# Level products of a gated linear attention on 32-key column tiles, the scaled keys on VectorE, and the last output tile in two pieces

### Which function is being tuned?

```python
def hgrn2_mixer(q, f_logit, i, g, lb, o_gain):
    ...
    bc = jnp.cumsum(to_chunks(logf, HG_DK), axis=3)
    causal = jnp.tril(jnp.ones((HG_CHUNK, HG_CHUNK), dtype=bool))[:, :, None]
    def step(state, xs):
        qt, kt, vt, bt = xs
        inter = jnp.einsum('bhtc,bhcv->bhtv', qt * jnp.exp(bt), state)
        diff = bt[:, :, :, None, :] - bt[:, :, None, :, :]
        decay = jnp.exp(jnp.where(causal, diff, -jnp.inf))
        scores = jnp.einsum('bhtc,bhsc,bhtsc->bhts', qt, kt, decay)
        intra = jnp.einsum('bhts,bhsv->bhtv', scores, vt)
        ...
def second_block(...):
    ...
        hp = rms_norm_2(x, norm_ple_g[layer])
        x = x + jax.nn.sigmoid(hp @ w_ple_gate[layer]) * (p[layer] @ w_ple_proj[layer])
    return x
```

### What does the change do?

Level products are made on tiles of 32 keys: the result goes to 32 partitions of the bank at the keys' own place, with only the queries of those 32 tokens (16 of them, 32 in the last level); in the first level (m = 32) the 32 keys of the first half of each 64 meet the 32 queries of the second half. The scaled keys are formed on VectorE, ahead of the queries. The last output tile (tile 7) is formed in two pieces of 256 columns in two banks: products, sigmoid, multiplication, addition and store by piece. The transposes of x move to slots 5, 6, 7, 8, 8, 9, 9, 10.

```diff
--- before.py
+++ after.py
@@ -197,7 +197,7 @@
     residual("out2", 3)
     s.append(("up", "up2"))
     residual("down2", 4, [(4, ("pT",))])
-    run(["pproj", "pgate"], [(1, ("sum", 4)), (4, ("sumsq", 4)), (4, ("rstd", 4)), (6, ("rtok", 4))] + [(7 + j, ("xback", j)) for j in range(8)])
+    run(["pproj", "pgate"], [(1, ("sum", 4)), (4, ("sumsq", 4)), (4, ("rstd", 4)), (6, ("rtok", 4))] + [(at, ("xback", j)) for j, at in enumerate((5, 6, 7, 8, 8, 9, 9, 10))])
     return s
 
 
@@ -214,6 +214,10 @@
 def transposed_before(i, unit):
 
     return sum(len(transposed(j)) for j in range(i)) + transposed(i).index(unit)
+
+
+
+PIECES = (slice(0, S // 2), slice(S // 2, S))
 
 
 def chunks(q):
@@ -287,6 +291,8 @@
             take(("pT", 1), 6)
         elif x[0] == "xback":
             take(x, 4 + (x[1] + 3) % 4)
+        elif x == ("slot", "pgate", 1, 0):
+            take("last", 7)
     return use
 
 
@@ -478,6 +484,7 @@
         p_full, p_done, p_hi, p_lo = (sem(n) for n in ("p_full", "p_done", "p_hi", "p_lo"))
         xback_done, xback_ready = sem("xback_done"), sem("xback_ready")
         out_ready, out_full = sem("out_ready"), sem("out_full")
+        piece_done, piece_taken = sem("piece_done"), sem("piece_taken")
 
         def gate(name, j):
 
@@ -632,9 +639,10 @@
                     e.dma_start(ptok[:, :, :], a["p_2"][0, 0].rearrange("(t p) c -> p t c", p=P)).then_inc(p_full, 16)
             for j in range(8):
                 half, tb = j // TB, j % TB
-                e.wait_ge(out_ready, j + 1)
-                e.dma_start(out[0, tb * P:(tb + 1) * P, half * 512:(half + 1) * 512], otok[:, j, :]).then_inc(out_full, 16)
-            e.wait_ge(out_full, 2 * TB * 16)
+                for i, c in enumerate(PIECES if j == 7 else (slice(0, S),)):
+                    e.wait_ge(out_ready, j + i + 1)
+                    e.dma_start(out[0, tb * P:(tb + 1) * P, half * 512 + c.start:half * 512 + c.stop], otok[:, j, c]).then_inc(out_full, 16)
+            e.wait_ge(out_full, (2 * TB + 1) * 16)
 
 
         @block.gpsimd
@@ -703,16 +711,6 @@
 
                     e.wait_ge(x_ready, 3 * DC)
                     e.memset(hK[:, :, :], 0.0).then_inc(hgs["zero"], 1)
-                elif x[0] == "hg_qk":
-
-                    m = LEVELS[x[1]]
-                    k_, e_, o_ = (t[:, :, :].rearrange("p h (n w) -> p (h n) w", w=2 * m)[:, :, 0:m] for t in (hk, hE, hK))
-                    e.wait_ge(hgs["zero"], 1)
-                    e.wait_ge(hgs["exp"], x[1] + 1)
-                    if x[1]:
-
-                        e.wait_ge(hgs["lev_done"], HH * x[1])
-                    e.tensor_tensor(o_, k_, e_, ALU.mult).then_inc(hgs["K"], 1)
 
 
         def tokens_of(t, kind):
@@ -961,6 +959,12 @@
                     for n in range(first, end):
                         if OWNER[name][n] != "a":
                             continue
+                        if (name, g, n) == ("pgate", 1, 3):
+                            e.wait_ge(piece_done, 1)
+                            e.activation(gate(name, 7)[:, PIECES[0]], ps[3][:, 0:S // 2], ACT.Sigmoid, scale=row_scale(name, n)).then_inc(piece_taken, 1)
+                            tile_ready(e, name, g, n)
+                            e.activation(gate(name, 7)[:, PIECES[1]], ps[7][:, 0:S // 2], ACT.Sigmoid, scale=row_scale(name, n)).then_inc(taken["a"], 1)
+                            continue
                         tile_ready(e, name, g, n)
                         bank = ps[first_bank(name, g) + n][:, :]
                         if name in vtok:
@@ -1074,11 +1078,15 @@
 
                 for n in range(4):
                     j = 4 * g + n
-                    tile_taken(e, "pgate", g, n)
                     tile_taken(e, "pproj", g, n)
                     e.wait_ge(xback_ready, j + 1)
-                    link(e.tensor_tensor(otok[:, j, :], pproj[:, j, :], gate("pgate", j), ALU.mult))
-                    e.tensor_tensor(otok[:, j, :], otok[:, j, :], xback[:, j, :], ALU.add).then_inc(out_ready, 1)
+                    for i, c in enumerate(PIECES if j == 7 else (slice(0, S),)):
+                        if j == 7 and i == 0:
+                            e.wait_ge(piece_taken, 1)
+                        else:
+                            tile_taken(e, "pgate", g, n)
+                        link(e.tensor_tensor(otok[:, j, c], pproj[:, j, c], gate("pgate", j)[:, c], ALU.mult))
+                        e.tensor_tensor(otok[:, j, c], otok[:, j, c], xback[:, j, c], ALU.add).then_inc(out_ready, 1)
                 return
             for n in range(first, end):
                 if OWNER[name][n] != "d":
@@ -1290,13 +1298,14 @@
                 e.nop().then_inc(hgs["diff"], 1)
             elif x[0] == "hg_qk":
                 lev, m = x[1], LEVELS[x[1]]
-                q_, e_, Q_ = (blocks(t, 2 * m) for t in (hq, hE, hQ))
+                q_, k_, e_, Q_, K_ = (blocks(t, 2 * m) for t in (hq, hk, hE, hQ, hK))
                 e.wait_ge(hgs["exp"], lev + 1)
                 if lev:
                     e.wait_ge(hgs["lev_done"], HH * lev)
                 else:
                     e.wait_ge(hgs["zero"], 1)
                     e.wait_ge(curved["hq"], 1)
+                e.tensor_tensor(K_[:, :, 0:m], k_[:, :, 0:m], e_[:, :, 0:m], ALU.mult).then_inc(hgs["K"], 1)
                 e.tensor_tensor(Q_[:, :, m:], q_[:, :, m:], e_[:, :, m:], ALU.mult).then_inc(hgs["Q"], 1)
             elif x[0] == "hg_merge":
 
@@ -1607,6 +1616,17 @@
                 elif name == "pproj" and k == 0:
                     e.wait_ge(p_lo, 1)
 
+            def piece_products(k, i):
+
+                pos = (PH["pgate"].slot0 + PH["pgate"].kc + k) % SPLIT_SLOTS
+                x_hi, x_lo = operand("pgate", k)
+                t = slice(3 * P, 4 * P)
+                if k == 0 and i == 1:
+                    bank_wait(e, "last")
+                for m, (l, r) in enumerate(((x_hi, w_lo), (x_lo, w_hi), (x_hi, w_hi))):
+                    mm = e.matmul(ps[3 + 4 * i][:, 0:S // 2], l[:, t], r[:, pos, PIECES[i]], start=k == 0 and m == 0, stop=k == DC - 1 and m == 2)
+                return mm
+
             def tile_products(name, g, k, banks, n):
 
                 p = PH[name]
@@ -1649,6 +1669,14 @@
                 for n in range(4):
                     if k == 0:
                         bank_check(n)
+                    if (name, g, n) == ("pgate", 1, 3):
+                        for i in range(2):
+                            for kk in range(k, p.kc) if k == first else [k]:
+                                mm = piece_products(kk, i)
+                            if k == first and i == 0:
+                                mm.then_inc(piece_done, 1)
+                        mm.then_inc(tile_done if k == first else slot_used, 1)
+                        continue
                     for kk in range(k, p.kc) if k == first else [k]:
                         mm = tile_products(name, g, kk, banks, n)
                         if n == 3 and kk < p.kc - 1:
@@ -1758,11 +1786,14 @@
                         e.wait_ge(hgs["Q"], lev + 1)
                         e.wait_ge(hgs["K"], lev + 1)
                     q_, k_ = (hQ, hK) if lev < 6 else (hq, hk)
+
+                    tiles = [(at, at + 32) for at in range(0, S, 64)] if lev == 0 else [(at, at) for at in range(0, S, 32)]
                     for h in range(HH):
                         bank = bank_wait(e, ("lev", lev, h))
-                        for pr in range(TB):
-                            c = slice(pr * P, (pr + 1) * P)
-                            mm = e.matmul(of_level(lev, bank[:, c]), k_[:, h, c], of_level(lev, q_[:, h, c]), start=True, stop=True)
+                        for k0, q0 in tiles:
+                            r, c = k0 % P, slice(q0, q0 + 32)
+                            o, q = (t if lev == 0 else of_level(lev, t) for t in (bank[r:r + 32, c], q_[:, h, c]))
+                            mm = e.matmul(o, k_[:, h, k0:k0 + 32], q, start=True, stop=True, skip_group_check=True)
                         mm.then_inc(hgs["lev_done"], 1)
                 elif what == "hg_kt":
                     e.wait_ge(hgs["scale"], 3)
```

### Where does the old version spend its time?

How to read it: one execution, slowest core, us unless ns; L and a number is a source line. 1 busy time by engine, 2 the same in 40 slices (tenths; PEclk the granted TensorE clock), 3 DMA queues, 4 the chain that set the end, 5 groups by cost and what they waited for, 6 DMA issues and landing times.

```text
span 1588.4 us, 22178 instructions
## 1 busy us (share of the span) xinstructions
PE 1579.4 (99%) x7398; PEld 1271.7 (80%) x7398; DVE 645.5 (41%) x1073; ACT 693.8 (44%) x1195; POOL 751.6 (47%) x585
## 2 busy tenths in 40 slices
PE   9999999999999999999999999999999999999998
PEld 7877777788888888888878887777888888888887
DVE  5344366444345554122476544443442122210234
ACT  5655454434544444233543544655453333322342
POOL 6633366554544445453676333333545444444441
PEclk9999999999999999999999999999999999999999
DMA  5422222222433333332322224222333333333331
GB/s 189 141 80 61 67 74 64 76 83 78 122 94 88 94 106 106 94 99 73 99 76 73 73 67 139 69 70 71 102 96 98 94 99 94 111 100 93 98 95 60
DMA packets 103203, 145.52 MB, mean 92 GB/s; under 512 B 11093, under 2 KB 56894, under 8 KB 102990
## 3 DMA queue, kind: packets, MB, share of 16 engines
q1 hardware_dynamic: 102958, 142.30, 30.9%
q10 hardware_dynamic: 160, 2.11, 0.4%
HBM read 142.24 MB, written 2.13 MB: 91 GB/s over the span
## 4 chain that ended last, share of the span: by engine, by line
PE 98%; DVE 1%; DMA 0%; issue 0%; POOL 0%; SPq 0%; ACT 0%; DVEq 0%; POOLq 0%
PE bank L1621 88%; PE bank L1542 2%; PE bank L1569 2%; PE bank L1557 2%; PE bank L1765 2%; DMA xtok<-in_x 0%; PE bank L1753 0%; PE bank L1788 0%; PE bank L1805 0%; PE bank L1744 0%; PE bank L1745 0%; PE bank L1799 0%; PE bank L1826 0%; POOL work L701 0%; PE bank L1698 0%
## 5 line engine op out<-in xcount | busy, mean ns | idle before, releaser
L653 POOL TENSOR_TENSOR w_lo<-w_raw,w_hi 128x512 fp32r<-128x512 f32 x516 | 693.7, 1352 | 791.2 <-ACT w_hi L854 790.5
L854 ACT ACTIVATE w_hi<-w_raw 128x512 fp32r<-128x512 f32 x516 | 319.2, 628 | 661.1 <-PE bank L1621 588.6
L1621 PE MATMUL bank<-h_hi,w_lo 128*128 128x512 f32 x1244 | 489.8, 394 | 0.0
L1621 PE MATMUL bank<-h_hi,w_hi 128*128 128x512 f32 x1244 | 484.6, 390 | 0.0
L1621 PE MATMUL bank<-h_lo,w_hi 128*128 128x512 f32 x1244 | 484.1, 389 | 0.0
L1621 PEld LDWEIGHTS bank<-h_hi,w_lo 128*128 128x128 f32 x1244 | 233.6, 188 | 49.4 <-issue 1.2
L1621 PEld LDWEIGHTS bank<-h_hi,w_hi 128*128 128x128 f32 x1244 | 233.5, 188 | 49.5
L1621 PEld LDWEIGHTS bank<-h_lo,w_hi 128*128 128x128 f32 x1244 | 233.7, 188 | 47.0
L1227 DVE TENSOR_TENSOR bank<-bank,rstd 128x512 f32<-128x512 f32 x88 | 60.1, 700 | 261.6 <-PE bank L1621 261.6
L1621 PE MATMUL bank<-g_hi,w_lo 128*128 128x512 f32 x352 | 137.0, 389 | 0.0
L1621 PE MATMUL bank<-g_hi,w_hi 128*128 128x512 f32 x352 | 136.9, 389 | 0.0
(11 more groups left out here) (289 smaller groups left out, 1796.8 us busy)
## 6 DMA issues: line engine op xcount, KB each, us to landing
w_raw<-in_w_in SPq DMA_DIRECT2D x168, 256.0 KB
w_raw<-in_w_ffn_up SPq DMA_DIRECT2D x88, 256.0 KB
w_raw<-in_w_ffn_down SPq DMA_DIRECT2D x88, 256.0 KB
w_raw<-in_w_ffn_gate SPq DMA_DIRECT2D x88, 128.0 KB
w_raw<-in_w_ffn_up SPq DMA_DIRECT2D x88, 128.0 KB
w_raw<-in_w_out SPq DMA_DIRECT2D x32, 256.0 KB
w_raw<-in_w_branch_a SPq DMA_DIRECT2D x16, 256.0 KB
w_raw<-in_w_branch_b SPq DMA_DIRECT2D x16, 256.0 KB
```

Source lines behind the costliest of these rows:

```text
L653: e.tensor_tensor(w_lo[:, pos % SPLIT_SLOTS, :], w_raw[:, pos % RAW_SLOTS, :], w_hi[:, pos % SPLIT_SLOTS, :].bitcast(F32), ALU.subtract).t ...
L854: e.activation(w_hi[:, pos % SPLIT_SLOTS, :], w_raw[:, r, :], ACT.Copy).then_inc(hi_full, 1)
L1621: mm = e.matmul(ps[banks + n][:, :], l, r, start=k == 0 and i == 0, stop=k == p.kc - 1 and i == 2)
```

### What were the times without the change?

| | before |
|---|---|
| time, median of 3 runs | 1590.37 us (1590.37 to 1590.65) |
| profiled execution: its own time | 1590.07 us |
| profiled execution: span | 1588.4 us |
| instructions | 22178 |
| TensorE busy | 1579.4 us (99%), 7398 matrix instructions |
| weight loads | 1271.7 us (80%) |
| VectorE busy | 645.5 us (41%) |
| ScalarE busy | 693.8 us (44%) |
| GpSimd busy | 751.6 us (47%) |
| chain that ended last | TensorE 98%, VectorE 1%, all else below 1% |
| line L1765 (level products) in that chain | 2% |
| granted TensorE clock | 1.0 in the windows looked at |

### What happened to the run time?

New time over old: 0.9953, so close to no change.

The changed kernel takes 1582.91 us (median of 5, 1581.25 to 1584.19) beside 1590.37 us: 7.5 us less, a ratio of 0.9953 with a 95% interval of 0.9939 to 0.9966. The forecast was 1587.5 us with a range down to 1584.5, so the change gave more than twice the forecast gain. The execution that was profiled after the change took 1584.19 us and was the slowest of the five; the one profiled before took 1590.07.

What follows compares the result with a forecast made beforehand. TensorE, busy for 99% of the span, was taken to bound the kernel everywhere. Gains of 2.5 us at the level products and 0.6 us at the tail, put at 2.9 to 3.1 us, gave 1587.5 us, range 1584.5 to 1598.

Steps and rivals of the forecast that it cites:

- 2.5 us at the level products: Seven levels: 832 small instructions would take 22.5 us where 224 larger ones took about 25, a gain of 2.5 us.
- 0.6 us at the end: Last output tile: halved operations save about 0.8 us, the smaller store 0.1, half-size products add 0.3; net gain 0.6 us.
- the price of a small instruction: Level products: 27 ns per instruction, from an estimate of 25 to 32 ns with four column groups; break-even 30 ns.
- The rival: Level products: issue floor near 64 ns makes 832 pairs about 52 us, time 1617 us; at 40 ns 1598; slower 0.25.
- TensorE hardly waits there: Level products: VectorE's extra multiplications and GpSimd's freed time count only if TensorE begins to wait; no time was assigned.

### Why was the prediction wrong?

**Direction and place were right, the gain was more than twice the forecast one.** The forecast was a gain of 2.9 us, from 2.5 us at the level products and 0.6 us at the end (their sum is 3.1; for the lower figure of 2.9 it names no term); measured were 7.5 us.

**The main cause.** The column tiles of 32 keys made TensorE's level products (the seven rounds of small products from which the scores are built) 15.2 us shorter: seven levels took 24.5 us before and 9.3 after. With the tiles as the only edit the kernel took 1580.98 us beside 1590.5, 9.5 us less, while the keys alone on VectorE took 1592.25 and the new end alone 1589.8. So the tiles account for the whole gain, and the keys on VectorE take some of it back.

**The step that failed: the price of a small instruction.** The forecast took 27 ns each, from an estimate of 25 to 32 ns that was drawn from tiles of 64 weight columns, where one half of the array cost 0.13 us each and two halves in turn half of that. The tiles of 32 columns took 9.8 ns each (128 in 1.26 us) with four column groups in turn and 17.7 ns (64 in 1.13 us) with two. That estimate had scaled only by the number of groups and left the tile at its old size. Ordered so that each group's instructions follow one another, the same 128 instructions took 2.66 us, 20.8 ns each. So both factors work: the smaller tiles take a level from 3.49 to 2.66 us, and the four groups in turn from 2.66 to 1.26. Within the size it is the 32 weight columns, as far as the runs tell: twice as many moving columns, in the last level, changed no burst by more than 0.03 us in either order, but no run changed the weight columns alone. At 9.8 ns the same sum would have had 8 to 9 us for 832 instructions, not 22.5.

The overlap is what the Trainium skill, "TensorE: Matmul & The Clock Gate", section "The mechanism", describes: tiles at different positions of the array run at the same time. The trace agrees in this, 9.8 ns against 20.8 ns for the same instructions in another order. The same section has weight loads overlap running products only where the row groups differ; here every tile takes all 128 rows and only the column group differs, and the order still halved the time, so the measurement decides. The same page, section "Wait — 56ns, not 53.3ns?", gives about 25 ns as the least distance from start to start of matrix instructions; by it the 832 would have taken about 21 us, an estimate. The traces show 9.8 ns, and they decide.

**The rival was wrong in its price.** The forecast named an issue floor of 40 to 64 ns per instruction as the strongest way to a slower kernel, because the half-size tiles had shown no less than 64. There was no such floor down to 9.8 ns. The 64 ns were the cost of those tiles, not a limit of issue. (At 64 ns the 832 instructions would take 53 us, not the 52 of that sum.)

**The step that failed the other way: "TensorE hardly waits there".** It was read that VectorE's and GpSimd's work at the levels did not count, since TensorE had waited only 0.2 us in the stretch with the levels. But that wait of 0.2 us, at the second level, was itself the sign that nothing was to spare: in the trace before, GpSimd finished the level's keys at 821.04 us and TensorE started the level at 821.14. With the tiles alone, the first level took 1.14 us in place of 3.49, so that TensorE came 2.3 us earlier to the second level, and it waited 2.4 us there. In the changed kernel VectorE began that level's differences only at 815.82 us, behind its work for the forget gate, and ended its queries at 823.64, where TensorE was there at 820.14: it waited 3.4 us.

At the levels behind it the room shrank in the same way. From one level to the next it had been 11.7 us (three slots of 2.72 us and 3.49) and became 9.4. The chain that makes a level's scaled operands (differences, exponential, copying of the previous level's results, keys, queries, on VectorE and ScalarE) took 9.9 us for the third level, from 823.74 to 833.59 us, and 7.5 for the fourth, where GpSimd was mostly idle. TensorE did not wait for the third level's operands, but it waited 2.7 us ahead of it in two waits for banks of the values' tiles, finished products that ScalarE (0.7 us) and VectorE (2.0 us) had still to copy out. Behind these two it ran part of 4.6 us at a mean granted clock of 0.65, between the levels of 2.4 and 1.2 GHz; before these waits, and 4.6 us later, it was 1.0. At the sixth level it waited 0.5 us. In all, 15.2 us of shorter level products left 6.85 us in the stretch from the first level to the transposes of the keys behind the last.

**What the keys on VectorE did.** The forecast counted them as free. They cost 1.75 us alone (1592.25 beside 1590.5), and with them back on GpSimd the whole change took 1580.16 us in place of 1582.91, 2.75 us less. (Of five executions each, the slowest of the one, 1581.3, and the fastest of the other, 1581.25, just meet; in the traces the stretch of the levels is 3.7 us shorter.) The trace shows how: VectorE works in program order, and its taking of two finished tiles stood behind both multiplications of a level, so TensorE waited 2.0 us for their banks. The second of the two was slow as well, 2.32 us in place of 1.23; GpSimd had begun its work on the weights during the first. With the keys on GpSimd this wait was gone, no large products or levels ran at half clock in that stretch, and the mean granted clock was 1.0. In the traces about 2.1 of the 3.7 us are waits and about 1.4 the lower clock; no run changed the clock alone.

**Could the given-back time be had by moving the levels?** Not by the one other placing that was run, which moved the level products and VectorE's work for them to later slots. The waits at the second and sixth levels and for the values' tiles vanished, and others of 2.6, 2.4 and 0.7 us came in their place. The 2.6 us were for tiles that VectorE takes behind a level's keys and queries, the 2.4 us for tiles behind its multiplication of the keys for the state. The time was 1582.84 us. With the keys on GpSimd waits of 2.4, 0.7 and 1.3 us remain. The 2.4 us are what the shorter first level gains and the second cannot use; a remedy was not tried.

**The end was right.** Forecast were 0.6 us. In the traces the way from the last product to the end of the span fell from 5.00 to 3.95 us, and the half-size products, at 0.12 us as estimated, gave back 0.33: 0.7 us. Alone it took 1589.8 beside 1590.49 us, whose interval includes no change. The traces are sharper: from the transposes behind the levels to the end of the span the five kernels with the new end took 693.0 to 693.1 us, and the three with the old one 693.8.

### What carries over to other kernels?

Products that need only the diagonal blocks of a larger tile can be cut into 32-column tiles whose results go to different groups of 32 partitions, issued in turn: here four times as many instructions took a third of the time, and the order alone was worth a factor of two. "TensorE hardly waits here" is true only of the present length of TensorE's work: before shortening it by 2 us per level, add up the chain that feeds the next level and compare it with the new room. A wait of 0.2 us in the trace before is a warning and not a comfort, as it shows that the chain already ends when TensorE arrives. And work moved to an engine with idle time still stands in that engine's program order; look at which finished tiles it takes next and who waits for their banks.

### What did the runs show of the hardware that was not expected?

- Load and multiplication of a tile of 128 rows by 32 columns with 16 moving columns in fp32 took 9.8 ns from one to the next over 128 of them, with four column groups in turn, 20.8 ns group after group. With 32 moving columns and four groups it was 9.9 ns (128 in 1.27 us): the moving columns, 16 or 32, did not show.
- An operation of 128 x 1024 with two inputs on VectorE took 1.22 us where GpSimd was idle (at 841.08 us after) and 2.32 us where GpSimd already worked at the weights' low parts (831.27, GpSimd busy from 830.69 to 834.71). The time went with whether GpSimd was at work when VectorE's operation began. In all eight traces, from 805 to 880 us, such operations that began while GpSimd was idle took 1.20 to 1.26 us, also the 23 beside which GpSimd ran for 1 us or more (with the keys on GpSimd: VectorE's from 818.28 for 1.23 us, GpSimd's from 818.38 for 3.35 us). Those that began with GpSimd at work took 1.39 to 3.73 us, most of them 2.3. On GpSimd the same size took 2.9 to 3.8 us. No run changed this alone, so the cause stays open.
- The granted clock fell behind idle times of TensorE of 2 to 3.5 us in some places and not in others. It fell behind 2.2 us in the changed kernel (0.65 in the 4.6 us after it), behind 2.8 us with the levels later (0.53), and at the end of 3.2 us with the groups one after the other (0.57). It did not fall behind 3.5 us at the second level of the changed kernel, nor behind 2.4 us with the keys on GpSimd.
